# Attention in a hybrid model on one core: where the softmax's row sums are divided out

### What does this kernel compute?

```python
def _chunk_causal_attention(q, k, v):          # first block; then multiplied by silu(z)
    ...
        sc = jnp.einsum('bhqd,bhkd->bhqk', qblk, kh).astype(jnp.float32) * scale
        sc = jnp.where(mask, sc, -jnp.inf)
        p = jax.nn.softmax(sc, axis=-1)
        return jnp.einsum('bhqk,bhkd->bhqd', p.astype(vh.dtype), vh)
...
def memory_attention(q, k, v):                 # second block; the others differ in their masks
    s = jnp.einsum('bhqd,bhkd->bhqk', q, k).astype(jnp.float32) * (HEAD_DIM ** -0.5)
    p = jax.nn.softmax(s, axis=-1).astype(v.dtype)
    return jnp.einsum('bhqk,bhkd->bhqd', p, v)
...
    y = jnp.concatenate([oa * jax.nn.silu(a_g), ob * jax.nn.silu(b_g), om * jax.nn.silu(m_g)], axis=-1)
    return x + jnp.einsum('bte,ed->btd', y, w_out)
```

### What does the change do?

The exponentials are turned and multiplied with the values unscaled. Once for each pair, VectorE takes the inverses of the pair's 8 columns of row sums, ScalarE spreads them to `spread_inv` (128 tokens x 4 blocks x 128 features, 64 of each head), and TensorE turns its four 128x128 blocks into bank 3, which the value products of the same pair then use too. In block 1 VectorE multiplies the turned inverses into the gate `z_b`, which the eviction multiplies anyway; in block 2 ScalarE copies them to the place of the pair's output, and VectorE multiplies the bank by them, and from the sixth pair on by the gate in a second instruction. The causal and the chunk mask share one tile, of which the last 128 columns are loaded again before block 2.

```diff
@@ -198,8 +198,7 @@
     w_hi = place("w_hi", [P, RING, T], F32R)
     w_lo = place("w_lo", [P, RING, T], F32R)
     ident = place("ident", [P, P])
-    mask_chunk = place("mask_chunk", [P, T])
-    mask_causal = place("mask_causal", [P, T])
+    mask_square = place("mask_square", [P, T])
     mask_dilated = place("mask_dilated", [P, T])
     inv_freq = place("inv_freq", [P, HALF])
     cos1 = place("cos1", [P, NT, HALF])
@@ -227,6 +226,7 @@
     neg_max = place("neg_max", [P, 64])
     row_sum = place("row_sum", [P, 64])
     row_inv = place("row_inv", [P, 64])
+    spread_inv = place("spread_inv", [P, NT, P])
     exp_table = place("exp_table", [P, 1])
 
     top[0] = (top[0] + 127) // 128 * 128
@@ -527,7 +530,8 @@
             self.lead, self.middle = {}, {}
             self.begin = [[] for _ in self.steps]
             for m, mine in enumerate(self.steps_of):
-                self.begin[mine[0]].insert(0, ("scale", m))
+                if m % NT == NT - 1:
+                    self.begin[mine[-1]].insert(0, ("invert", m // NT))
                 if mine[0] >= 2:
                     self.begin[mine[0] - 2].append(("scores", m))
             self.fill(fill, weight)
@@ -607,11 +611,11 @@
 
     def attention_1(l):
         mla = Kind("mla", MH, 1, QK, lambda h, t: q[:, t, h, :], lambda h, t: k[:, t, h, :],
-                   lambda h, t: v_mla[:, t, h, :], lambda i: i + 1, lambda i: mask_chunk[:, T - (i + 1) * P:T])
+                   lambda h, t: v_mla[:, t, h, :], lambda i: i + 1, lambda i: mask_square[:, T - (i + 1) * P:T])
         a = Stream(1, l, [mla], l * UNITS_1, [((1, l, "qkc"), KD), ((1, l, "vc"), KD)],
                    lambda n: 2 if n == 0 else 1)
         a.lead = {5: [("turn", 0, 0)], 6: [("turn", 0, 1)], 7: [("scores", 0)]}
-        a.begin[0] = [("scores", 1), ("scale", 0)]
+        a.begin[0] = [("scores", 1)]
         a.middle[0] = [("scores", 2)]
         for g in range(1, MH // 2):
             for x in range(2):
@@ -774,13 +778,22 @@
 
         def turn_probs(a, n):
             m, j0, j1 = a.steps[n]
-            pe.wait_ge(probs_scaled, a.first_unit + m + 1)
+            pe.wait_ge(probs_ready, 2 * (a.first_unit + m + 1))
             key = a.key("T", n)
             bank = aux_open(key, T_BANK)
             for x in range(2):
                 for j in range(j0, j1):
                     c = (x * (j1 - j0) + j - j0) * P
                     last = pe.transpose(bank[:, c:c + P], probs[a.where][m % 3][:, x, j * P:(j + 1) * P], ident[:, :])
+            last.then_inc(full_of(key), 1)
+
+        def inverses(a, g):
+
+            pe.wait_ge(inverses_spread, a.first_unit // NT + g + 1)
+            key = a.key("R", g)
+            bank = aux_open(key, O_BANK)
+            for i in range(NT):
+                last = pe.transpose(bank[:, i * P:(i + 1) * P], spread_inv[:, i, :], ident[:, :])
             last.then_inc(full_of(key), 1)
 
         def values(a, g):
@@ -806,6 +819,8 @@
 
             for n, (m, _, _) in enumerate(a.steps):
                 g, i = a.units[m]
+                if g and n == a.first_step_of(g):
+                    inverses(a, g - 1)
                 for event in a.begin[n]:
                     begin(a, *event)
                 work = a.side[n][0]
@@ -860,6 +875,7 @@
                     pe.wait_ge(late_loaded, 16 * N_LATE)
                 pe.matmul(bank[:, :], w_gu[:, l, m * P:(m + 1) * P], g_T[:, :],
                           start=True, stop=True).then_inc(full_of(key), 1)
+            inverses(a, MH // 2 - 1)
             gemm(gi_of(1, l, "zc"), "tokens", ks=range(0, 1))
             values(a, MH // 2 - 1)
             gemm(gi_of(1, l, "zc"), "tokens", ks=range(1, KD))
@@ -887,6 +903,7 @@
         def tail(block, l, act, ready, done=0, stream=None):
 
             if block == 2:
+                inverses(stream, len(stream.pairs) - 1)
                 gemm(gi_of(block, l, "out", 0), "tokens", act, ready, range(done, done + 1))
                 values(stream, len(stream.pairs) - 1)
                 done += 1
@@ -1091,13 +1108,31 @@
                 act.activation(rows, rows, ACT.Exp, bias=neg_max[:, c:c + 1], scale=-1.0,
                                accum_out=row_sum[:, c:c + 1]).then_inc(probs_ready, 1)
 
+        def inverses_out(a, g):
+
+            bank = aux_wait_full(act, a.key("R", g))
+            act.activation(y2_place(g), bank[:, :], ACT.Copy).then_inc(read_of(a.key("R", g)), 1)
+
+        def spread_inverses(a, g):
+
+            if g:
+                aux_wait_full(act, a.key("R", g - 1))
+            c = a.column(g * NT)
+            act.wait_ge(rows_inverted, a.first_unit // NT + g + 1)
+            act.activation(spread_inv[:, :, :].rearrange("p i (x d) -> p (i x) d", x=2),
+                           row_inv[:, c:c + 2 * NT].unsqueeze(2).to_broadcast([P, 2 * NT, HD]), ACT.Copy)               .then_inc(inverses_spread, 1)
+
         def attention(a, evict_beside, extra):
 
             for n, (m, j0, j1) in enumerate(a.steps):
+                if a.block == 2 and m >= NT and n == a.first_step_of(m // NT):
+                    inverses_out(a, m // NT - 1)
                 split_beside(split, a, n, evict_beside)
                 for event in a.begin[n] + a.middle.get(n, []):
                     if event[0] == "scores":
                         exponentials(a, event[1])
+                if n == a.steps_of[m][-1] and m % NT == NT - 1:
+                    spread_inverses(a, m // NT)
                 bank = aux_wait_full(act, a.key("T", n))
                 g = m // NT
                 if g and n == a.first_step_of(g):
@@ -1177,6 +1212,8 @@
                     part_yb(g - 1)
 
             attention(a, None, after_step)
+            if l == DEPTH - 1:
+                act.dma_start(mask_square[:, T - P:T], w["k_mask_causal"][:, T - P:T]).then_inc(causal_loaded, 16)
             split.beside(gi_of(1, l, "zc"), 0)
             part_yb(MH // 2 - 1)
             aux_wait_full(act, a.key("k", MH // 2 - 1, 1))
@@ -1330,6 +1367,7 @@
                     part_y2(a, hi_at[n])
 
             attention(a, evict_gates, after_step)
+            inverses_out(a, 7)
             part_y2(a, 7)
             tail(2, l)
 
@@ -1494,7 +1532,7 @@
             elif what == "scores":
                 scores(a, *of)
             else:
-                scaled(a, *of)
+                inverted(a, *of)
 
         def turned(a, g, x):
             kind = a.pairs[g][0]
@@ -1523,33 +1561,27 @@
                                          in1=kind.mask(i), scale=-kind.scale, scalar=3.0e38, op0=ALU.add, op1=ALU.min,
                                          accum_out=neg_max[:, c:c + 1]).then_inc(read_of(key), 1)
 
-        def scaled(a, m):
-
-            c, keys = a.column(m), a.kind(m).n_keys(m % NT) * P
-            dve.wait_ge(probs_ready, 2 * (a.first_unit + m + 1))
-            mark(dve.reciprocal(row_inv[:, c:c + 2], row_sum[:, c:c + 2]))
-            settle()
-            for x in range(2):
-                rows = probs[a.where][m % 3][:, x, 0:keys]
-                ins = dve.tensor_scalar(rows, rows, row_inv[:, c + x:c + x + 1], None, ALU.mult)
-                if x:
-                    ins.then_inc(probs_scaled, 1)
-                else:
-                    mark(ins)
+        def inverted(a, g):
+
+            c = a.column(g * NT)
+            dve.wait_ge(probs_ready, 2 * (a.first_unit + (g + 1) * NT))
+            dve.reciprocal(row_inv[:, c:c + 2 * NT], row_sum[:, c:c + 2 * NT]).then_inc(rows_inverted, 1)
 
         def evicted_out(a, g, evict_out):
             evict_out(g, aux_wait_full(dve, a.key("O", g)), read_of(a.key("O", g)))
 
-        def attention(a, evict_out, evict_beside, extra, drain=None):
+        def attention(a, evict_out, evict_beside, extra, drain=None, inverses_out=None):
 
             for n, (m, _, _) in enumerate(a.steps):
                 for event in a.begin[n] + a.middle.get(n, []):
                     if drain and event[0] == "turn":
                         drain(event[1])
                     begin(a, *event)
+                g = m // NT
+                if inverses_out and g and n == a.first_step_of(g):
+                    inverses_out(g - 1)
                 split_beside(split, a, n, evict_beside)
                 extra(n)
-                g = m // NT
                 if g and n == a.first_step_of(g):
                     evicted_out(a, g - 1, evict_out)
 
@@ -1727,9 +1759,15 @@
                 dst = {"qkc": qk_c, "vc": vc}[group_key[gi][2]]
                 evict_now(gi, lambda b: dst[:, b, :])
 
-            def gate_out(p, bank, read):
+            def gate_inverses(p):
                 if p == 0:
                     wait_gemm_read(dve, gi_of(1, l, "zb"))
+                key = a.key("R", p)
+                bank = aux_wait_full(dve, key)
+                dve.tensor_tensor(z_b[:, p, :], bank[:, :], z_b[:, p, :], ALU.mult).then_inc(read_of(key), 1)
+
+            def gate_out(p, bank, read):
```

(31 more changed lines are left out.)

### Where does the old version spend its time?

One profiled execution on the slowest core, in us unless ns is written; L12 is line 12 of the kernel. 1 busy time (PEld: TensorE's weight loads), 2 busy tenths in 40 slices (PEclk: granted clock), 3 DMA queues, 4 the chain that ended last, 5 costly groups with the idle time before them and its releaser, 6 DMA issues.

```text
span 1671.1 us, 21692 instructions
## 1 busy us (share of the span) xinstructions
PE 1601.1 (96%) x8121; PEld 1317.0 (79%) x8121; DVE 993.0 (59%) x2214; ACT 730.1 (44%) x1503; POOL 48.1 (3%) x76
## 2 busy tenths in 40 slices
PE   6999999999999999999999999999989999998999
PEld 6887778788887887777788887998766789975677
DVE  4597655444344488756443445487876555688663
ACT  4444444333233443543433334435456554344662
POOL 0000001000001000001000001000000010000000
PEclk9999999999999999999999999999999999999999
DMA  7332122333333332112333232331112223211121
GB/s 221 88 88 75 51 64 64 101 89 89 102 98 95 93 90 76 51 51 77 88 89 101 89 126 82 104 86 54 57 29 73 91 87 95 79 51 42 35 76 63
DMA packets 80884, 136.24 MB, mean 82 GB/s; under 512 B 8190, under 2 KB 33420, under 8 KB 80780
## 3 DMA queue, kind: packets, MB, share of 16 engines
q1 hardware_dynamic: 77264, 129.48, 26.0%
q10 hardware_dynamic: 3516, 5.37, 1.0%
HBM read 132.74 MB, written 2.10 MB: 81 GB/s over the span
## 4 chain that ended last, share of the span: by engine, by line
PE 75%; DVE 17%; ACT 5%; issue 2%; DMA 0%; ACTq 0%; POOL 0%; DVEq 0%
PE gemm_bank L699 61%; PE aux_bank L766 4%; PE aux_bank L795 3%; DVE w_lo L1367 3%; PE aux_bank L783 3%; DVE rope L1466 2%; ACT w_hi L1044 1%; PE aux_bank L754 1%; DVE head_sums L1419 1%; DVE probs L1522 1%; ACT probs L1091 1%; DVE kT L1506 1%; DVE probs L1534 1%; PE aux_bank L671 1%; PE aux_bank L730 1%
## 5 line engine op out<-in xcount | busy, mean ns | idle before, releaser
L1044 ACT ACTIVATE w_hi<-raw 128x512 fp32r<-128x512 f32 (+3 forms) x524 | 305.6, 587 | 669.6 <-PE gemm_bank L699 668.2
L1367 DVE TENSOR_TENSOR w_lo<-raw,w_hi 128x512 fp32r<-128x512 f32 (+3 forms) x524 | 330.3, 636 | 442.6 <-ACT w_hi L1044 441.0
L699 PE MATMUL gemm_bank<-act_hi,w_hi 128*128 128x512 f32 x768 | 316.5, 412 | 7.9 <-DVE mq_flat L1407 3.8
L699 PE MATMUL gemm_bank<-act_hi,w_lo 128*128 128x512 f32 x768 | 300.4, 391 | 0.0
L699 PE MATMUL gemm_bank<-act_lo,w_hi 128*128 128x512 f32 x768 | 299.8, 390 | 0.0
L699 PE MATMUL gemm_bank<-w_hi,act_hi 128*128 128x384 f32 (+3 forms) x736 | 269.6, 366 | 6.1 <-DVE bq L1407 2.9
L699 PE MATMUL gemm_bank<-w_lo,act_hi 128*128 128x384 f32 (+3 forms) x736 | 257.6, 350 | 0.0
L699 PE MATMUL gemm_bank<-w_hi,act_lo 128*128 128x384 f32 (+3 forms) x736 | 257.4, 350 | 0.0
L699 PEld LDWEIGHTS gemm_bank<-act_hi,w_hi 128*128 128x128 f32 x768 | 144.7, 188 | 43.8 <-issue 11.2
L699 PEld LDWEIGHTS gemm_bank<-act_lo,w_hi 128*128 128x128 f32 x768 | 144.8, 189 | 31.8 <-issue 2.9
L699 PEld LDWEIGHTS gemm_bank<-act_hi,w_lo 128*128 128x128 f32 x768 | 144.4, 188 | 31.0
(11 more groups left out here) (287 smaller groups left out, 2087.9 us busy)
## 6 DMA issues: line engine op xcount, KB each, us to landing
raw<-in_w_in SPq DMA_DIRECT2D x104, 512.0 KB, 3.6
raw<-in_w_in SPq DMA_DIRECT2D x64, 384.0 KB, 3.3
raw<-in_w_out SPq DMA_DIRECT2D x32, 512.0 KB, 3.7
raw<-in_w_branch SPq DMA_DIRECT2D x24, 512.0 KB, 3.7
raw<-in_w_mem_kv SPq DMA_DIRECT2D x8, 512.0 KB, 3.6
raw<-in_w_in SPq DMA_DIRECT2D x16, 256.0 KB, 2.8
raw<-in_w_in SPq DMA_DIRECT2D x8, 416.0 KB, 4.7
x<-in_x SPq DMA_DIRECT2D x4, 512.0 KB, 5.2
```

The lines of the kernel that those rows point to most:

```text
L699: last = pe.matmul(o, a, c, start=begin and n == 0, stop=end and n == 2)
L1044: act.activation(w_hi[:, s % RING, 0:n], raw[:, p % RAW, kk % PIECE, 0:n], ACT.Copy)\
L1367: dve.tensor_tensor(w_lo[:, s % RING, 0:n], raw[:, p % RAW, kk % PIECE, 0:n], w_hi[:, s % RING, 0:n].bitcast(F32), ALU.subtract).then_inc( ...
```

### How fast was the old version?

| what | value |
|---|---|
| median of 3 runs | 1673.65 us (1673.57 to 1677.04) |
| the profiled execution's own time | 1672.92 us |
| its span | 1671.1 us |
| TensorE matmul busy | 1601.1 us (96%), 8121 instructions |
| VectorE busy | 993.0 us (59%), 2214 instructions |
| ScalarE busy | 730.1 us (44%), 1503 instructions |
| mean granted TensorE clock | 0.996 of full speed |
| matmul busy from 160 to 230 us (attention, block 1, first layer) | 68.47 of 70 us |
| matmul busy from 1050 to 1290 us (block 2, first layer) | 226.91 of 240 us |
| matmul busy from 1400 to 1560 us (block 2, second layer) | 147.09 of 160 us; VectorE 125.05, ScalarE 70.64 |

### Did it help?

The kernel now needs 1.1% more time.

The changed kernel took 1692.83 us (median of 4 runs, 1690.96 to 1696.35) against 1674.13 us before (also 4 runs; the first three of them gave the 1673.65 us of the table before): a ratio of 1.0111, 95% interval 1.0089 to 1.0133. It is 18.7 us slower, where 5.7 us faster was forecast and the range ended at 1680 us.

What follows compares the result with a forecast made beforehand. TensorE was taken as the bound, busy 1601.1 of 1671.1 us. The sum was 1673.65 - 17 - 3 + 10.4 + 3 + 1 = 1668 us, with 1660 to 1680 us in 8 cases of 10.

Steps and rivals of the forecast that it cites:

- scaling taken away, with other waits of VectorE: Before the turns of the probabilities: TensorE gets back 17 us of waits for scaling, and 3 us of other VectorE waits.
- 24 groups of four turns: On TensorE, one group per pair of heads: 0.43 us each, 10.4 us in all, all on the path.
- late spread: Before the turns of the inverses: ScalarE's spread, put at 0.6 us, is mostly hidden; 3 us allowed for those not hidden.
- the rest: Behind the last pair of each layer of block 2: 1 us for a longer chain, where VectorE multiplies twice.
- VectorE's relief: Across the kernel: VectorE, less loaded, shortens other waits, such as the 4.8 us for kT; 3 us taken.
- ScalarE idles 0.84 us before each eviction: Before the probabilities' 136 evictions: ScalarE idles 114.3 us, 0.84 us each, so most spreads of 0.6 us are hidden.
- The longer chain behind a layer's last pair: At the end of each layer of block 2: VectorE now multiplies twice behind the last pair, 1 us.
- The strongest way to a slower kernel: In the pairs' steps: 8 us given back, not 20, spread stops TensorE 0.3 us per pair; 1684 us; slower had 0.24.
- waits that only change their name: On TensorE: waits for scaled probabilities turn into waits for kT, scores or split weights, giving back 8 us instead of 20.

### Why the forecast missed

The changed kernel took 1692.8 us (1674.1 before), where 1668 us was forecast. The main cause of the slowdown: TensorE had to wait for ScalarE's spread of the inverses, since in ScalarE's order the spread stood behind the last step's weight rounding and exponentials, and in four steps behind gate evictions and two table loads as well. TensorE's matmuls stood idle 23.1 us there in 18 waits, and with the spread moved ahead of that work (and VectorE's inversion a step earlier) the same kernel took 1668.46 in place of 1692.83 us. With ScalarE's order left as it was, and TensorE's turns of the inverses put behind the scores of the next pair instead, it took 1674.89 us. The measured terms in us; the kernel before took 1673.67 us beside the experiments, and the changed kernel was timed in another session, beside 1674.13 us:

| term | forecast | measured | by |
|---|---|---|---|
| scaling taken away, with other waits of VectorE | -20 | -19.5 | the kernel before without it: 1654.14 |
| 24 groups of four turns | +10.4 | +9.0 | the turns done twice: 1677.48 less 1668.46 |
| late spread | +3 | +24.4 | the spread early: 1692.83 less 1668.46 |
| the rest | +1 | +5.3 | what remains: 1668.46 less 1654.14 less 9.0 |

The measured terms add up to 19.2 us, 1692.83 less 1673.67. The 24.4 us hold some 3 us of scatter: between runs at the same mean granted clock, 0.996, the difference is 21.5 us. The kernel with the early spread, at 1668.46 us, is 5.2 us faster than the kernel before, and near the forecast of 1668 us; but that is in part luck, since the 3 us forecast for the spread were not there and the rest was 4.3 us more than forecast.

- *The scaling of the probabilities costs TensorE 17 us in waits, and VectorE's relief 3 us more.* Right as a sum of 20 us: the kernel before without the scaling was 19.5 us faster. How the 19.5 us divide between the waits for the scaling and VectorE's relief was not separated. The idle time of the matmuls fell by 11.8 us and their busy time by 7.7 us. VectorE's work on the scaling was put at 83 us from listed durations; without it VectorE was busy 68.3 us less (924.7 for 993.0 us), but that figure was no term of the sum.
- *The turns cost 0.43 us a group, all on the path.* Right, a little too much: 0.38 us, from doubling them.
- *ScalarE idles 0.84 us before each eviction on average, so a spread of 0.6 us is mostly hidden; 3 us for the rest.* This is the step that failed: 24.4 us. The size of the spread was right (612 ns). The mean over 136 evictions of turned probabilities was the wrong number. The spread stands only in the last step of a pair, and there, in 18 of 24 pairs, ScalarE came out of its exponentials of a later unit too late, with no idle time left in which the spread could hide. The mean also says nothing of the two pairs in each layer of block 2 where ScalarE, in that very step, evicts two or three gate banks between two table loads of 1.28 us: four waits of 2.75, 3.69, 2.74 and 3.69 us, 12.9 of the 23.1 us. Before the change ScalarE was equally late there, but what TensorE did next (scores, filler) did not need it.
- *The longer chain behind a layer's last pair costs 1 us.* Too small for all that remains, 5.3 us, and most of the rest does not stand at that place. From the value products of the sixth pair in block 2's first layer to the first wait of the next layer, the kernel with the early spread took 48.4 us (1290.60 to 1339.00), and the kernel without scaling 47.3 us (1282.10 to 1329.44). The two groups of turns in between are 0.8 us of that, so the chain cost some 0.3 us there, by one profiled execution of each. With the spread early, TensorE waited 4.3 us (4 times) before the value products for ScalarE's copies of the turned inverses, which must leave the bank first; the kernel without scaling had 2.8 us (2 times) at that place, for the turned probabilities. The waits for gate evictions and masked scores grew by 1.0 and 0.6 us. These three make 3.1 us, and the idle time of the matmuls grew by 2.9 us in all (from 58.2 to 61.1 us); the other 2.2 us of the 5.3 are not placed.
- *The strongest way to a slower kernel: only 8 us are given back, and the spread behind the exponentials stops TensorE 0.3 us a pair, 1684 us.* It named the mechanism that won, at about a third of its size: 24.4 us over 24 pairs are 1.0 us a pair. Its other half, waits that only change their name, came true in small part. With the scaling left out, the wait for masked scores came to 3.6 us (none listed before) and that for VectorE's eviction of the memory queries grew from 3.8 to 5.7 us, but that for kT fell from 4.8 to 3.9 us, and the kernel was 19.5 us faster where this reading gave back 8.

The Trainium skill states in "PSUM — Partial Sum Buffer", section "Engine vs sequencer instructions", that ScalarE's queue is strictly first in, first out. The trace agrees: a spread whose input was written by 1291.66 us started at 1297.61 us, behind everything ahead of it in the program.

### What carries over to other kernels?

A new hand-over to the engine that bounds a kernel is priced from the step in which it stands, and not from a mean over all steps: list what the other engine has ahead of it in program order there, table loads too, and what the bounding engine has left to do before it needs it. That an engine was late in a step before the change, with nobody waiting, is a warning. If the work is ready early, put the small instruction at the head of the step, or the one that needs it behind other work. Here the first (with its input a step earlier) gave 24.4 us and the second 17.9 us; the two were not tried together.

### What did the runs show of the hardware?

- A 128x128 fp32 turn is listed at 273 ns, but 96 more of them, in groups of four, added 9.0 us, 94 ns each. The listed durations overlap: four turns are listed at 0.60 us together and the next four start 0.43 us after them.
- Between the turned probabilities' eviction and the gates', ScalarE loads a table, which takes 1.28 us; the load starts 0.03 us after the instruction before it ends (1292.27 us) and the gate eviction starts within 0.02 us of the load's end (load at 1292.30 us, eviction at 1293.59 us). The Trainium skill, "ScalarE activation tables: per-element evaluation and per-set limits", section "What a function is on this engine", gives one load as 1283 ns, and the trace agrees. The exponentials behind the gates need another load (1295.32 us), so each set of gate evictions among exponentials pays for two.
